# Rounding of six weight units moved from ScalarE to GpSimd in a two-block transformer kernel

### Which function is being tuned?

```python
def rglru_mixer(h, w_in, conv_w, conv_b, w_ra, b_ra, w_ix, b_ix, lam, w_out):
    u = h @ w_in                                  # 256x1024 @ 1024x3072
    xb, yb = u[..., :D_RNN], u[..., D_RNN:]       # D_RNN = 1536
    y = jax.nn.gelu(yb)
    xc = lax.conv_general_dilated(xb, ...) + conv_b
    r = jax.nn.sigmoid(jnp.einsum('bsni,nij->bsnj', xg, w_ra) + b_ra)
    i = jax.nn.sigmoid(jnp.einsum('bsni,nij->bsnj', xg, w_ix) + b_ix)
    ...
    return (rec * y) @ w_out
```

### What was edited?

GpSimd casts the units y0 to y5 (2, 6, 10, 12, 14 and 15) in ScalarE's place, each at its place in the order of units, in the same program as the memsets of the gate units. ScalarE skips them. VectorE's subtraction of such a unit waits for GpSimd's counter, and that of another for ScalarE's counter, which now counts fewer units.

```diff
--- before.py
+++ after.py
@@ -339,6 +339,11 @@
         NU = len(units)
         AHEAD = U[("gate", 2, 1)]
 
+
+        POOL_UNITS = [0] + [u for u in range(NU) if u in [U[("y", n)] for n in range(6)]]
+        rounded_at = {u: (sig["rounded_first"], 2 + POOL_UNITS.index(u)) if u in POOL_UNITS else
+                      (sig["rounded"], u + 1 - sum(x_ <= u for x_ in POOL_UNITS)) for u in range(NU)}
+
         def hi_of(u):
             return ahead_hi if u == AHEAD else whi[u % N_SPLIT]
 
@@ -563,6 +568,11 @@
             pool.tensor_copy(whi[0][:, 1024:2048], raw[0][:, 1024:2048]).then_inc(sig["rounded_first"], 1)
             pool.memset(xb[:, :, 0:CONV - 1], 0.0).then_inc(sig["zero_pad"], 1)
             for u, (kind, src) in enumerate(units):
+                if u and u in POOL_UNITS:
+                    pool.wait_ge(raw_landed[u % N_RAW], raw_at[u])
+                    if u >= N_SPLIT:
+                        pool.wait_ge(sig["unit_used"], u - N_SPLIT + 1)
+                    pool.tensor_copy(whi[u % N_SPLIT][:, :], raw[u % N_RAW][:, :]).then_inc(sig["rounded_first"], 1)
                 if kind == "gates":
                     pool.wait_ge(sig["low_done"], u - N_RAW + 1)
                     pool.memset(raw[u % N_RAW][:, :], 0.0).then_inc(sig["gates_zeroed"], 1)
@@ -1376,6 +1386,8 @@
                 while split_next[0] <= min(U[key] + beyond, NU - 1):
                     u = split_next[0]
                     split_next[0] += 1
+                    if u in POOL_UNITS:
+                        continue
                     n, np_ = width(u)
                     act.wait_ge(raw_landed[u % N_RAW], raw_at[u])
                     if u == AHEAD:
@@ -1931,7 +1943,7 @@
                     split_next[0] += 1
                     n, np_ = width(u)
                     r, h, l = raw[u % N_RAW][0:np_], hi_of(u)[0:np_], lo_of(u)[0:np_]
-                    dve.wait_ge(*((sig["rounded"], u) if u else (sig["rounded_first"], 2)))
+                    dve.wait_ge(*rounded_at[u])
                     tt(l[:, 0:n], r[:, 0:n], h[:, 0:n].bitcast(F32), ALU.subtract).then_inc(sig["low_done"], 1)
 
             def add_half(i, t, n, alpha=None):
```

### Where does the old version spend its time?

The page is one execution under the profiler, slowest core; times in us unless marked ns, Lnnn a source line. Parts: engine busy times, 40 slices in busy tenths (PEclk is TensorE's granted clock), DMA queues, the critical chain, the costliest instruction groups (busy, mean ns, idle before and its releaser), DMA issues.

```text
span 1094.1 us, 17321 instructions
## 1 busy us (share of the span) xinstructions
PE 1063.4 (97%) x7241; PEld 960.8 (88%) x7241; DVE 713.9 (65%) x937; ACT 563.8 (52%) x798; POOL 32.9 (3%) x47
## 2 busy tenths in 40 slices
PE   6999999999999999998999999999999998999997
PEld 6998889999988998776899999897789988898986
DVE  6789766554569866774575555575657687555556
ACT  6899564444456554553554354454456444444441
POOL 2000010000000000000100000000000101000000
PEclk9999999999999999999999999999999999999999
DMA  7655557555644873002575555654343564655541
GB/s 221 207 169 192 193 162 232 193 192 193 193 144 133 237 245 116 1 1 78 152 266 187 195 193 190 193 191 155 120 145 122 181 219 148 212 192 183 196 134 39
DMA packets 127885, 183.62 MB, mean 168 GB/s; under 512 B 7056, under 2 KB 103504, under 8 KB 127680
## 3 DMA queue, kind: packets, MB, share of 16 engines
q1 hardware_dynamic: 126432, 178.36, 50.0%
q0 software_dynamic: 1232, 4.08, 1.4%
q10 hardware_dynamic: 144, 0.08, 0.0%
HBM read 181.45 MB, written 1.05 MB: 167 GB/s over the span
## 4 chain that ended last, share of the span: by engine, by line
PE 90%; DVE 6%; ACT 1%; issue 1%; DMA 0%; DVEq 0%; ACTq 0%
PE bank L617 87%; PE bank L620 4%; DVE wlo L1919 2%; DVE xres L1925 1%; ACT work L1372 0%; DVE bn L2727 0%; DVE rr L2117 0%; DMA xres<-in_x 0%; DVE xtl L1919 0%; ACT whi L1385 0%; DVE ii L1919 0%; DVE xtl L1925 0%; DVE o L1919 0%; DVE bank L1919 0%; DVE ahead_lo L1919 0%
## 5 line engine op out<-in xcount | busy, mean ns | idle before, releaser
L1919 DVE TENSOR_TENSOR wlo<-raw,whi 128x2048 fp32r<-128x2048 f32 (+2 forms) x173 | 389.2, 2255 | 214.1 <-ACT whi L1385 213.9
L1385 ACT CAST whi<-raw 128x2048 fp32r<-128x2048 f32 (+4 forms) x172 | 322.9, 1883 | 167.2 <-PE bank L617 166.4
L617 PE MATMUL bank<-xth,whi 128*128 128x256 f32 x1280 | 358.0, 281 | 2.8 <-DVE wlo L1919 1.1
L617 PE MATMUL bank<-xtl,whi 128*128 128x256 f32 x1280 | 352.9, 277 | 0.0
L617 PE MATMUL bank<-xth,wlo 128*128 128x256 f32 x1280 | 351.8, 277 | 0.6 <-DVE wlo L1919 0.6
L617 PEld LDWEIGHTS bank<-xth,whi 128*128 128x128 f32 x1280 | 240.2, 188 | 5.1 <-issue 2.6
L617 PEld LDWEIGHTS bank<-xth,wlo 128*128 128x128 f32 x1280 | 239.5, 188 | 0.8 <-DVE wlo L1919 0.8
L617 PEld LDWEIGHTS bank<-xtl,whi 128*128 128x128 f32 x1280 | 240.0, 188 | 0.1
L617 PE MATMUL bank<-whi,xth 128*128 128x512 f32 (+2 forms) x208 | 80.0, 394 | 4.5 <-DVE xtl L1919 4.5
L617 PE MATMUL bank<-wlo,xth 128*128 128x512 f32 (+2 forms) x208 | 77.7, 383 | 0.0
L1372 ACT ACTIVATE pb<-bank,nm 128x128 f32<-128x128 f32 (+1 forms) x96 | 39.6, 418 | 70.4 <-DVE nm L2616 31.6
(11 more groups left out here) (280 smaller groups left out, 1453.6 us busy)
## 6 DMA issues: line engine op xcount, KB each, us to landing
raw<-in_ffn_w_gu SPq DMA_DIRECT2D x40, 1024.0 KB, 5.0
raw<-in_w_ff SPq DMA_DIRECT2D x32, 1024.0 KB, 5.2
raw<-in_ffn_w_down SPq DMA_DIRECT2D x22, 1024.0 KB, 5.0
raw<-in_w_in SPq DMA_DIRECT2D x20, 1024.0 KB, 5.2
raw<-in_a_w_in SPq DMA_DIRECT2D x11, 1024.0 KB, 6.2
raw<-in_b_w_q SPq DMA_DIRECT2D x8, 792.0 KB, 5.1
raw<-in_a_w_out SPq DMA_DIRECT2D x6, 1024.0 KB, 4.9
raw<-in_kv_w SPq DMA_DIRECT2D x6, 1024.0 KB, 5.2
```

The lines of the kernel that those rows point to most:

```text
L617: return pe.matmul(out_, lhs, rhs, start=start, stop=stop, skip_group_check=True)
L1385: act.copy(hi_of(u)[0:np_, 0:n], raw[u % N_RAW][0:np_, 0:n]).then_inc(sig["rounded"], 1)
L1919: return dve.tensor_tensor(out_, x, y, op)
```

### What were the times without the change?

| | before |
|---|---|
| median of 3 runs | 1095.19 us (1094.13 to 1096.55) |
| the profiled execution, its own time | 1096.07 us |
| its span in the trace | 1094.1 us |
| TensorE matmul busy | 1063.4 us (97%) |
| VectorE busy | 713.9 us (65%) |
| ScalarE busy | 563.8 us (52%) |
| GpSimd busy | 32.9 us (3%) |
| mean granted TensorE clock | 0.997 |

### What happened to the run time?

The edit cost 1.2% of the run time.

The kernel became slower: 1110.66 us (median of 4 runs, 1109.21 to 1111.15) against 1095.33 us (median of 4 runs, 1094.13 to 1096.55). The medians stand 15.3 us apart, a quotient of 1.0140. The ratio on record is a little smaller, 1.0116 with a 95% interval of 1.0094 to 1.0139; the record does not say how it was formed. The forecast was 1101.2 us, with a range that ended at 1106.0: right in direction, too small by more than half.

What follows compares the result with a forecast made beforehand. The prediction took TensorE to bound the first 95 us. g3 coming 4.7 us later plus 1 to 2 us of contention made about 6 us slower, so 1101.2 us, range 1097.0 to 1106.0.

Steps and rivals of the forecast that it cites:

- what sets the end: In the first 95 us TensorE sets the time, with work for the whole of most slices.
- relief is worth little: ScalarE's loss of six casts of about 1.9 us gives back little more than TensorE's idle 1.2 us.
- the mechanism: On GpSimd each gate unit's memset waits behind a y cast, holding later loads in the in-order queue; g3 4.7 us later.
- y3 should land near 72 us: Load of y3 lands near 72 us; then cast to 74, memset to 76, issue to 83, g3 landed near 85.
- fall into the same 4.7: Smaller TensorE stalls before g1 and x5 are contained in g3's delay of 4.7 us, from 83.8 to near 88.5.
- Contention: Six more long GpSimd operations beside a VectorE 80 to 90% busy add an estimated 1 to 2 us.

### Why the time came out at 1110.7 us and not at 1101.2

**The main cause** is an order in one in-order program. (x and y units of the weights are columns of the input projection, g units the gate weights; x5, g3 and so on are their places in the stream.) GpSimd's memset of a gate unit's buffer was put behind the cast of a y unit. That closed a loop: the y unit's load lands, GpSimd casts it, clears the next gate buffer, SyncE issues that unit's twelve loads (6.3 to 7.4 us), and the next y load is issued only behind them. With the memsets moved ahead of the casts, and all six casts left on GpSimd, the ratio to the kernel before fell from 1.0116 to 1.0022. With ScalarE doing all casts and only the order imposed, it was 1.0133. The traces say the same: the mixer ended 11.8 us late with the change, 2.9 us with the memsets moved ahead, and 13.6 us when only the order was imposed.

**Right: what sets the end, and that relief is worth little.** The forecast said that ScalarE's six casts of 1.9 us could give back little more than the 1.2 us for which TensorE stood still. ScalarE's busy time fell by 10.7 us and nothing was gained, not even with the memsets moved ahead of the casts.

**Right: the mechanism.** The forecast named the loop, and that TensorE would wait before g1, x5 and g3. In the trace it waited there 2.66, 1.25 and 3.11 us, and before g2 1.35 (before the change 0.43 and 0.59 us before g2 and g3, and nothing at the other two).

**Wrong: "y3 should land near 72 us".** This is the step that failed: the loop's turns up to the landing of y3, the last y unit with a gate unit behind it, were priced too short. It landed at 76.3 us. This carries nearly all the error at g3. From that landing on the forecast counted 16.5 us to g3's low part (88.5 less 72); the trace has 17.0 (93.3 less 76.3: cast 2.50, memset 1.81, issue 7.4, landing 1.6 behind the last issue, cast 1.69, subtraction 2.02). The forecast gave no working for its 72, but the runs show what it left out:

- Most of it is the turn itself. With the same waits and no work, y3 had landed by 70.3 us; with 2.3 us of memsets in place of each cast by 75.2; with 4.6 us by 81.1. Against the first of these, the forecast's 72 leaves less than 2 us for three casts, while three holds of 2.3 us, close to the 2.1 that it took for a cast, moved the landing by 4.9. About 3 of the 4.3 us are thus missing with casts of the forecast's own size (an estimate from these landings). A cast delays the issues behind it, and the loads behind those. The loads of x4, x5 and y2, issued together behind g1's, took from 48.15 to 60.6 us, so 12.5 us for 3 MB; the forecast priced the issuing of a gate unit's loads and named no price for three big loads that start at once.
- The rest is longer casts. It took each cast of a unit at 2.1 us, twice the cast of half a unit. The three ahead of y3's landing took 4.36, 3.03 and 1.89 us, 9.3 instead of 6.3, and y3's own 2.50. The long ones began beside a VectorE operation with two inputs in SBUF. The second began at 36.81 us; VectorE's subtraction ended at 38.08 and the cast at 39.84, so 1.8 us were left for it once VectorE let go. VectorE's next six operations then took 4.10 us instead of 2.56. The Trainium skill, in "SBUF — State Buffer", Who interferes with whom, says that such a VectorE instruction and a GpSimd instruction that reads SBUF contend, and that whichever starts first has the port for its whole length. The traces agree in both directions, and also in that memsets, which read nothing, left the same six operations at 2.46 us. The first cast was held longer than one instruction: it ended 1.8 us behind the second of two subtractions that VectorE made in a row.

**Half right: stalls ahead of g3 "fall into the same 4.7", and nothing comes after.** The stalls did fall into the delay of g3, which its loads set, but that delay was 9.5 us (93.40 against 83.85), and at the end of the mixer it was 11.8. The rest is clock and a wait. After the wait of 3.11 us TensorE ran some six matmuls at the full pace and then lost its clock: the granted clock was 0.56 and 0.59 from 94 to 98 us, the lower level of 1.2 GHz for most of it, and matmuls started every 0.21 instead of 0.12 us. At 0.83 mean over that slice of 10 us this is 1.7 us. The next wait was 1.12 us where it had been 0.64, which makes 0.5. 9.5, 1.7 and 0.5 give 11.7 of the 11.8. The forecast had no term for the clock; the kernel before had shown 1.00 all through the mixer.

**Contention had a place, but not as the main cause.** The forecast added 1 to 2 us for it. With only the order mended, 0.22% is left (interval 0.00 to 0.45), about 2.4 us. In that kernel's trace some 2.0 of the 2.9 us that it is late at the end of the mixer are a slower pace of matmuls (every 0.118 us instead of 0.113, at a granted clock of 1.00) in a stretch in which TensorE waited for nothing. So a cost of the casts outside the loop is not shown to differ from nothing. In the loop they were lengthened, as said. One more operation that a cast held, a VectorE subtraction of 2.38 us instead of 0.68 at 76.97 us, stood right before g2's start and made TensorE's wait there; g3 started when its loads let it, so this fell into the wait before g3.

**An estimate of the whole.** A hold of 2.3 us in each turn, by memsets that read nothing, cost 0.64%; one of 4.6 us cost 1.62%. The four casts in the loop average 2.95 us, which on a line between the two is 0.64 + 0.98 x (2.95 - 2.28) / (4.62 - 2.28), or 0.92%, beside the 1.16% measured. At the end of the mixer the same line, from 9.0 to 16.4 us, gives 11.1 us beside the 11.8 measured. That is interpolation between single traces and medians of four or five runs; within what these can tell, the order and the length of the casts account for the loss.

**Slack.** The same waits with no work behind them cost nothing beyond the noise (ratio 0.9998, and 1.7 us at the end of the mixer), though g3's memset came at 70.3 instead of 59.8 us. With that memset at 77.5 us (2.3 us of short memsets in each turn) the loss was 0.64%, at 78.8 (the change) 1.16%, at 83.6 (ScalarE's casts waited for) 1.33%, at 85.8 (4.6 us of short memsets) 1.62%.

**Left open:** past the mixer the profiled execution loses about 3 us more. In a stretch of the attention stage (500 to 560 us) the mean granted clock was 0.89 against 0.97 before, around which the delay grows from 11.8 to 13.7 us. The medians of all runs (15.3 us apart) ask for some 3.5 us beyond the mixer's 11.8, the ratio on record (1.0116, so 12.7 us) for about 1. The change is not needed for such a loss: with only y4 and y5 cast on GpSimd the profiled execution was 0.5 us late at the end of the mixer and 5.0 us late at 528, with a granted clock of 0.95 from 400 to 500 us where the kernel before had 1.00; and 25 runs of the kernel before took from 1094.2 us at a mean granted clock of 0.998 to 1103.2 at 0.990. Whether the change makes it more frequent is not shown.

### What carries over to other kernels?

Before work is moved to an idle engine, look at what already stands in that engine's program and who waits for it: a near-idle engine may be the gatekeeper of a load queue, and work put ahead of its short duty delays everything behind that queue. Put the duty first where its own conditions allow it. A loop of load, work and issue has to be priced by its whole turn, with its waits and with the load time of everything that starts together, and not by its busy times; and a long TensorE wait may cost clock on top. Before a rest of 0.2% is given a cause, compare the pace of the same matmuls in a stretch without waits.

### What did the runs show of the hardware?

- A GpSimd cast of 128x2048 fp32 to fp32r took 1.89 us where it was not held, as fast as ScalarE's (1.90), but up to 4.36 us beside VectorE operations with two SBUF inputs. The cast of 1.89 us held VectorE instead: an operation of 128x768 that started 0.26 us behind it took 2.45 us, where its like took 0.96. GpSimd memsets of the same size beside such operations took 1.81 us as ever.
- A fall of the granted clock lagged the wait once, and once did not. After 3.11 us of idle TensorE, matmuls first started every 0.12 us at full clock, from 94.2 us every 0.21 us, and from about 97.6 us every 0.12 us again. After 2.66 us of idle time the very first ones came every 0.21 us, until about 56.5 us. With waits of 1.25 and 1.35 us no fall followed. In between, the length of the wait alone did not decide: with GpSimd's memsets held back until ScalarE had cast, a wait of 2.21 us was followed by a granted clock of 0.50 (68 to 70 us); with 2.3 us of short memsets in each turn, a wait of 2.20 us at the same place was followed by 1.00.
- At a granted clock of 1.00 the same matmuls (128x256) started every 0.113 us in some stretches of tens of us and every 0.118 us in others, in several of the traces. What sets this is open.
